# A grouped mixture of experts on one core: from units of 64 rows on two column groups to pipelined units of 32 rows on four

## The chip, the cores and the metric

The kernel runs on one core of a Trainium2 chip. The core has a matrix engine (TensorE, "PE" in the profile), three element-wise engines (VectorE "DVE", ScalarE "ACT", GpSimd "POOL"), a queue engine (SyncE, "SP") and 16 DMA engines that move data between the chip's main memory and the on-chip memory of 128 partitions. The metric is the device time of one execution in microseconds (us).

## The reference

One layer of a streaming encoder for 512 prompt rows and 128 sample rows of width 1024. Two token mixers come first; the part that is changed is the mixture of experts at the end, on 640 rows:

```
affinity = softmax(hf @ w_router)                       # 16 experts in 4 groups of 4
best_group = argmax over groups of the sum of the group's two highest (affinity + b_router)
top_idx = the two best experts inside best_group        # 1280 (row, expert) pairs in all
gates = affinity of the two, divided by their sum
for e in range(16):
    hidden = silu(hf @ w_gate[e]) * (hf @ w_up[e])      # 1024 -> 512
    y = y + gates[:, e] * (hidden @ w_down[e])          # 512 -> 1024
x = x + g2 * y                                          # g2: a row for each of 9 conditionings
```

All is float32. The weights of an expert are three matrices of 2 MB.

## The kernel before

The program is written engine by engine, with semaphores; nothing schedules it. Some 800 us of it compute the mixers, the norm and the router. Then VectorE makes, from one-hot matrices and a few matmuls, a list of **units**: each expert's rows are cut into pieces of UNIT = 64, the last one padded with spare rows, so that an expert of c rows has ceil(c / 64) units. The number of units of each expert is loaded into registers (`unit_n`), and each engine runs a loop over them, expert by expert.

A unit's 64 rows are held as 128 half rows: partition r is the first half of row r, partition 64 + r the second half. The work of a unit goes round all engines:

- POOL copies the unit's row numbers into `idx_in` (L782) and issues an indirect DMA, the **gather**, that fetches the 128 half rows of 2 KB into `hx` (L784).
- PE transposes `hx` (L1636, `turn_x`, four transposes) and DVE copies the result to `hxT` (L1598). PE then multiplies (L2149, `project`): the 64 rows are the weights that are loaded into the array, and 128 columns of the expert's matrix move through it. Two such matmuls, on columns 0 to 63 and 64 to 127 of the array, are two column groups. In float32 a matmul is two load-and-multiply pairs in the trace, so a unit has 128 pairs for the gate and up matrices.
- ACT takes silu of the gate part (L1122), DVE multiplies with the up part (L1610), PE transposes (L2154), DVE copies (L1612), and PE multiplies with the down matrix (L2160, 16 pairs of 512 columns). All of it is in two halves.
- ACT scales the result by the routing weight (L1125), POOL multiplies with the g2 rows that a second indirect DMA, the **scale gather** (L791), has fetched (L815), and POOL issues the **scatter** (L819), an indirect DMA that adds the 128 half rows to `out_y` in main memory.

`hx`, `yj` and `g2_rows` have one buffer each. The weights lie in nine buffers, three experts of three matrices, and SP fetches the matrices of expert e when those of expert e - 3 have been used (`gate_used`, `up_used`, `down_used`, L670). In main memory a matrix has its rows one after another, so a partition's share of gate or up comes in eight pieces of 2 KB and that of down in four of 4 KB.

Of the kernel before, what the change touches and what calls it, by code (L numbers as in the profile page):

```python
# [33 lines left out]
P = 128  # L34
# [27 lines left out]
UNIT = 64  # L62
UNITS = NE + 2 * TOK // UNIT
# [15 lines left out]
NCF = 5 * 128 + 16 + 16 + 2 * UNITS + 4 * NT + 4 + 16  # L79
# [9 lines left out]
def host_constants():  # L89
# [10 lines left out]
    cf[:, 528:544] = np.arange(16) // EPG  # L100
# [6 lines left out]
    cf[:, c:c + 2 * NT] = 128 * (token // 64)  # L107
    cf[:, c + 2 * NT:c + 4 * NT] = 2 * (token % 64)
    c += 4 * NT
    cf[:, c:c + UNITS] = UNIT * (1 + np.arange(UNITS))  # L110
    cf[:, c + UNITS] = 2 * (TOK + i % UNIT)
    cf[:, c + UNITS + 1:c + UNITS + 1 + P] = np.arange(P) % UNIT
    cf[:, c + UNITS + 1 + P] = i // UNIT
    cf[:, c + UNITS + 2 + P:c + UNITS + 18 + P] = (i[:, None] % 32) == np.arange(16)
# [24 lines left out]
def build(nc, a, o, scratch):  # L139

    ctx = ExitStack()
    with ctx:
# [52 lines left out]
        job_end, spare_row = view(at, UNITS), view(at + UNITS, 1)  # L195
        iota_p = view(at + UNITS + 1, P)
        row_half = view(at + UNITS + 1 + P, 1)
        sum_groups = view(at + UNITS + 2 + P, 16)
# [116 lines left out]
        g2_rows = view(O_TMP + 2048, HALF)  # L315
        yw = view(O_TMP + 2688, HALF)
        cond_row = view(O_TMP + 2048 + HALF, UNITS + TOK // UNIT + 2).bitcast(U32)
        idx_g2 = view(O_TMP + 2048 + HALF + UNITS + TOK // UNIT + 2, 1).bitcast(U32)
# [4 lines left out]
        found = view(rt + 330, 2 * NT * UNITS, "p (c j) -> p c j", j=UNITS)  # L323
        over = view(rt + 330, NE * 9, "p (e k) -> p e k", k=9)
        assert rt + 330 + 2 * NT * UNITS <= O_TMP + 7168
        ids = view(st, 2 * (UNITS + TOK // UNIT + 2), "p (j a) -> p j a", a=2).bitcast(U32)
        unit_n = view(st + 96, NE).bitcast(I32)
        unit_0 = view(st + 112, NE).bitcast(I32)
        idx_in, idx_out = (view(st + 128 + i, 1).bitcast(U32) for i in range(2))
        unit_w = view(st + 130, UNITS + TOK // UNIT)  # L330
        assert 130 + UNITS + TOK // UNIT <= 180

# [5 lines left out]
        hx = view(O_TMP, HALF)  # L338
        hxT = view(O_TMP + 512, HALF, "p (c r) -> p c r", r=P)
        sil = [view(O_TMP + 1024 + 128 * i, 128) for i in range(2)]  # L340
        hid = [view(O_TMP + 1280 + 128 * i, 128) for i in range(2)]
        hidT = [view(O_TMP + 1536 + 128 * i, 128) for i in range(2)]
        yj = view(33792, HALF)
# [11 lines left out]
        h2_halves, y_halves = (r.rearrange("r (h n) -> (r h) n", h=2) for r in (h2d, yd))  # L355
        mod_halves = modd.rearrange("c (h n) -> (c h) n", n=HALF)
# [189 lines left out]
        def read(key, ins):  # L546
# [4 lines left out]
         x1_ld,  h2_st0, h2_st1, g2_ld, entries_ready,  # L551
         ro_st0, ro_st1) = (
            sem(n) for n in "c_ld cb_ld c9_ld rows_ld m9_st0 m9_st1 rot_ld rows_st kb_st0 kb_st1 bc2_ld "
                            "x1_ld h2_st0 h2_st1 g2_ld entries_ready "
# [23 lines left out]
        yw_ready, yw_free = sem("yw_ready"), sem("yw_free")  # L578
        mod_st, x1_st, idx_g2_ready, cond_ready = sem("mod_st"), sem("x1_st"), sem("idx_g2_ready"), sem("cond_ready")
# [7 lines left out]
        idx_in_ready, idx_out_ready, hx_ld, x_full, hxT_ready = (  # L587
            sem(n) for n in "idx_in_ready idx_out_ready hx_ld x_full hxT_ready".split())
        gate_full, up_full, sil_done, hid_done, hT_full, hidT_done = (
            [sem(f"{n}{i}") for i in range(2)] for n in "gate_full up_full sil_done hid_done hT_full hidT_done".split())  # L590
        down_full, yj_ready, y_st = (sem(n) for n in "down_full yj_ready y_st".split())

        held = {e: sem(f"held_{e}") for e in ("act", "dve", "pe", "pool")}
        zeros_ready, zeros_st, y_all = sem("zeros_ready"), sem("zeros_st"), sem("y_all")
# [48 lines left out]
        def _(sp):  # L643
# [42 lines left out]
            sp.wait_ge(hx_ld, 16)  # L686
# [7 lines left out]
            sp.wait_ge(y_all, 1)  # L694
# [3 lines left out]
        def _(pool):  # L698
# [20 lines left out]
            for t in range(NT):  # L719
                pool.wait_ge(ro_ready, t + 1)  # L720
                if t == 0:
                    pool.wait_ge(zeros_ready, 1)
                    pool.dma_start(yd[TOK:TOK + UNIT, :], zeros[0:UNIT]).then_inc(zeros_st, 16)
# [38 lines left out]
            pool.dma_start(brb, a["b_router"].unsqueeze(0).broadcast_to([P, NE])).then_inc(y_st, 16)  # L762
# [17 lines left out]
            def gather(u, n):  # L780

                g.tensor_copy(idx_in, ids[:, u, 0:1].rearrange("p j a -> p (j a)")).then_inc(idx_in_ready, 1)  # L782
                hold(idx_in_ready, n)
                pool.indirect_dma_start(hx, None, h2_halves,  # L784
                                        bass.IndirectOffsetOnAxis(ap=idx_in, axis=0)).then_inc(hx_ld, 16)

            def gather_scale(u, n):

                g.tensor_copy(idx_g2, cond_row[:, u]).then_inc(idx_g2_ready, 1)
                hold(idx_g2_ready, n)  # L790
                pool.indirect_dma_start(g2_rows, None, mod_halves,  # L791
                                        bass.IndirectOffsetOnAxis(ap=idx_g2, axis=0)).then_inc(g2_ld, 16)

            gather(slice(0, 1), 1)
            pool.wait_ge(x_full, 1)
            gather(slice(1, 2), 2)
            pool.sem_inc(yw_free, 1)
# [3 lines left out]
            gather_scale(slice(0, 1), 1)  # L801
            pool.wait_ge(x1_st, 16 * NT)
            pool.wait_ge(zeros_st, 16)
            for e in range(NE):
                n = g.value_load(unit_n[0:1, e:e + 1], min_val=1, max_val=TOK // UNIT)
                at = g.value_load(unit_0[0:1, e:e + 1], min_val=0, max_val=UNITS - 1)
                with pool.Fori(0, n) as i:
                    u = at + i
                    hold(x_full, u + 2)
                    gather(bass.ds(u + 2, 1), u + 3)  # L810
                    hold(y_st, u * 16 + 16)
                    g.tensor_copy(idx_out, ids[:, bass.ds(u, 1), 1:2].rearrange("p j a -> p (j a)")).then_inc(idx_out_ready, 1)
                    hold(yw_ready, u + 1)
                    hold(g2_ld, u * 16 + 16)
                    g.tensor_tensor(yj, yw, g2_rows, ALU.mult).then_inc(yj_ready, 1)  # L815
                    hold(idx_out_ready, u + 1)
                    hold(yj_ready, u + 1)
# [4 lines left out]
            hold(y_st, (at + n) * 16 + 16)  # L822
            hold(hx_ld, (at + n) * 16 + 32)
            hold(g2_ld, (at + n) * 16 + 16)
            pool.sem_inc(y_all, 1)
            pool.wait_ge(rows_st, 160)
            pool.wait_ge(ro_st[0], 96)
            pool.wait_ge(ro_st[1], 64)
# [1398 lines left out]
```

## Time and profile before

| | before |
|---|---|
| median of 3 runs (lowest to highest) | 1164.35 us (1163.94 to 1165.84) |
| the profiled execution | 1164.23 us |
| its span, first to last instruction | 1162.4 us |
| PE busy | 1062.3 us (91%) |
| DVE, ACT, POOL busy | 376.1, 244.4, 216.9 us |
| mean granted TensorE clock | 0.967 of 2.4 GHz |

Time outside the span is 1.8 us. PE is busy nearly all the time, but a busy PE is not one at its peak, since its records overlap. What counts for this change is the last third of the span.

### The profile page before, as it was taken

What the parts mean: (1) busy time and instruction counts of PE and PEld (TensorE: products, weight loads), DVE (VectorE), ACT (ScalarE), POOL (GpSimd) and SP (SyncE); (2) the same over time, 40 slices, a digit from 0 to 9 for tenths busy, and PEclk for the clock granted to TensorE, in tenths of its full rate; (3) what the DMA queues carried; (4) which work ended last, traced back from release to release, by engine and by line L of the source; (5) the groups of instructions that cost most, each with busy time, mean ns of one, the idle gap of its engine ahead of it and who ended that gap; (6) DMA issues with size and microseconds to landing.
All of it is one profiled execution on the core that took longest, in us unless ns stands there. A gap on an engine that the chain in (4) does not pass through costs nothing.

```text
span 1162.4 us, 21817 instructions
## 1 busy us (share of the span) xinstructions
PE 1062.3 (91%) x8635; PEld 711.0 (61%) x8635; DVE 376.1 (32%) x885; ACT 244.4 (21%) x490; POOL 216.9 (19%) x306
## 2 busy tenths in 40 slices
PE   5999999998989989899999998956999999999993
PEld 4445764455745767677677753425677777767762
DVE  3100828967858646100000003344111111111110
ACT  5011232116755345200000001221110101101010
POOL 1000110201000000030000010011444444444443
PEclk9999999999989999999999999975999999999997
DMA  9543555336000257960210036067897997999972
GB/s 354 222 154 110 207 175 187 116 115 206 1 1 1 74 185 251 292 179 1 94 52 0 1 142 258 37 238 278 271 321 249 330 380 244 348 372 381 381 260 49
DMA packets 103699, 218.44 MB, mean 188 GB/s; under 512 B 9822, under 2 KB 18062, under 8 KB 103363
## 3 DMA queue, kind: packets, MB, share of 16 engines
q1 hardware_dynamic: 89888, 179.11, 42.9%
q0 software_dynamic: 13712, 38.19, 11.2%
q8 instruction: 55, 0.90, 0.3%
q14 instruction: 26, 0.21, 0.0%
q10 hardware_dynamic: 18, 0.04, 0.0%
HBM read 200.81 MB, written 16.51 MB: 187 GB/s over the span
## 4 chain that ended last, share of the span: by engine, by line
PE 80%; DVE 8%; ACT 4%; issue 3%; DMA 3%; SPq 1%; POOL 0%; DVEq 0%; ACTq 0%; POOLq 0%
PE ps L2149 18%; PE ps L2040 12%; PE ps L1693 10%; PE ps L2160 9%; PE ps L2051 6%; PE ps L2095 4%; PE ps L1721 3%; PE ps L1740 3%; PE ps L1636 2%; PE ps L1654 2%; DMA mem<-in_w_in 2%; DMA mem<-in_x_sample 1%; PE ps L2154 1%; PE ps L1822 1%; ACT mem L984 1%
## 5 line engine op out<-in xcount | busy, mean ns | idle before, releaser
L2149 PEld LDWEIGHTS ps<-mem 128*64 128x64 f32 x3584 | 199.4, 138 | 25.1 <-issue 21.8
L2149 PE MATMUL ps<-mem 128*64 128x128 f32 x3584 | 210.5, 276 | 2.5 <-DVE mem L1598 0.9
L2040 PE MATMUL ps<-mem 128*128 128x320 f32 x512 | 139.2, 432 | 1.1 <-DVEq L1396 1.1
L2040 PEld LDWEIGHTS ps<-mem 128*128 128x128 f32 x512 | 97.2, 190 | 41.7 <-issue 1.3
L1693 PE MATMUL ps<-mem 128*128 128x512 f32 (+1 forms) x320 | 113.3, 514 | 1.8 <-ACT mem L944 0.9
L2160 PE MATMUL ps<-mem 128*64 128x512 f32 x448 | 107.1, 597 | 4.2 <-DVE mem L1612 1.7
L1693 PEld LDWEIGHTS ps<-mem 128*128 128x128 f32 x320 | 54.1, 190 | 58.6 <-issue 58.6
L757 POOL TENSOR_TENSOR mem<-mem 128x320 f32<-128x320 f32 x16 | 13.7, 859 | 389.1 <-DVEq L1437 389.1
L1636 PE MATMUL ps<-mem 128*128 128x128 f32 x432 | 64.5, 287 | 17.5 <-DVE mem L1465 7.8
L1434 DVE TENSOR_TENSOR mem<-mem,ps 128x320 f32<-128x320 f32 x32 | 15.6, 488 | 192.8 <-PE ps L2051 192.8
L1610 DVE TENSOR_TENSOR mem<-mem,ps 128x128 f32<-128x128 f32 x56 | 16.1, 288 | 189.3 <-PE ps L2149 189.3
L2095 PE MATMUL ps<-mem 128*128 128x512 f32 x160 | 70.6, 596 | 2.1 <-POOL mem L757 2.1
L2051 PE MATMUL ps<-mem 128*128 128x320 f32 x256 | 70.3, 433 | 0.1
L1636 PEld LDWEIGHTS ps<-mem 128*128 128x128 f32 x432 | 51.5, 147 | 30.6 <-issue 13.2
L2051 PEld LDWEIGHTS ps<-mem 128*128 128x128 f32 x256 | 48.6, 190 | 20.7 <-issue 0.6
L1125 ACT ACTIVATE mem<-ps,mem 128x512 f32<-128x512 f32 x28 | 19.3, 688 | 183.7 <-PE ps L2160 183.7
L2160 PEld LDWEIGHTS ps<-mem 128*64 128x64 f32 x448 | 31.1, 136 | 40.4 <-issue 40.4
L1071 ACT ACTIVATE mem<-ps 128x320 f32<-128x320 f32 x32 | 14.0, 437 | 185.8 <-PE ps L2040 185.8
L2095 PEld LDWEIGHTS ps<-mem 128*128 128x128 f32 x160 | 29.8, 190 | 37.6 <-issue 37.6
L819 POOL DMA_INDIRECT out_y<-mem x28 | 45.4, 1622 | 27.1 <-POOL mem L815 18.5
L1612 DVE COPY mem<-ps 128x128 f32<-128x128 f32 x56 | 16.3, 292 | 94.5 <-PE ps L2154 94.5
L1246 DVE MAX8 mem<-mem 128x8 f32<-128x644 f32 (+3 forms) x65 | 41.0, 631 | 2.2
(301 smaller groups left out, 1241.0 us busy)
## 6 DMA issues: line engine op xcount, KB each, us to landing
mem<-in_w_exp_gate SPq DMA_DIRECT2D x16, 2048.0 KB, 15.1
mem<-in_w_exp_up SPq DMA_DIRECT2D x16, 2048.0 KB, 20.8
mem<-in_w_exp_down SPq DMA_DIRECT2D x16, 2048.0 KB, 23.9
mem<-in_w_ada SPq DMA_DIRECT2D x12, 2048.0 KB, 14.7
mem<-in_w_in SPq DMA_DIRECT2D x9, 2048.0 KB, 13.9
mem<-in_cache_b_k SPq DMA_DIRECT2D x8, 1024.0 KB, 5.6
mem<-in_cache_b_v SPq DMA_DIRECT2D x8, 1024.0 KB, 9.0
mem<-in_w_out SPq DMA_DIRECT2D x2, 2048.0 KB, 11.6
```

What stands on the lines that cost most here:

```text
L819: pool.indirect_dma_start(y_halves, bass.IndirectOffsetOnAxis(ap=idx_out, axis=0), yj, None, compute_op=ALU.add).then_inc(y_st, 16)
L1246: step(v.max(top8, sc))
L1636: last = tr(dst[:, P * k:P * k + P], b, ident)
L1654: last = mm(b[32 * j:32 * j + 32, 0:P], w, x_, start=(k == 0), stop=(k == KD), skip_group_check=True)
L1693: last = mm(b[:, 0:w], hT[:, k, P * t:P * t + P], slab_k[n][:, k, 0:w], start=(k == 0), stop=(k == KD - 1))
L1721: last = mm(b, hT[:, k, P * t:P * t + P], slab_k[n_qa][:, k, :], start=(k == 0), stop=(k == KD - 1))
L1740: last = mm(b[:, 0:320], slab_k[n][:, k, P * m:P * m + P], hT[:, k, 320 * h:320 * h + 320], start=(k == 0), stop=(k == KD - 1))
L2040: last = mm(b[:, 0:320], w[:, k, P * (m % 4):P * (m % 4) + P], hT[:, k, 320 * h:320 * h + 320], start=(k == 0), stop=(k == KD - 1))
L2051: last = mm(b[:, 0:320], slab_4[slab_no[s_] % NSLAB][:, k, P * m:P * m + P], rows_of[:, k, 320 * h:320 * h + 320], start=(k == 0), stop=(k ...
L2095: last = mm(b, mergedT[:, k, P * t:P * t + P], slab_k[sn][:, k, :], start=(k == 0), stop=(k == KD - 1))
L2149: last = mm(b[UNIT * h:UNIT * h + UNIT, 0:P], x_, w[:, k, 256 * h + P * c:256 * h + P * c + P], start=(k == 0), stop=(k == KD - 1), skip_g ...
L2160: last = mm(bank(7)[UNIT * n:UNIT * n + UNIT, :], hidT[c][:, UNIT * h:UNIT * h + UNIT], w[:, 2 * h + c, 512 * n:512 * n + 512], start=(c = ...
```

## The change

- **Units of 32 rows.** A unit's 32 rows lie as 128 quarter rows of 1 KB. An expert of c rows has max(2, ceil(c / 32)) units; where the total is odd, the last expert gets one more. `project` puts four matmuls on the four column groups of 32 (32 rows as the loaded weights, 128 columns moving), `down` four of 256 columns. There are two transposes of x and one of the hidden part in a unit, and no halves any more.
- **A pipeline over units.** PE's body of unit u is: gate of u, transpose of the hidden part of u - 1, up of u, transposes of x of u + 1, down of u - 1. The first unit of each expert stands ahead of that expert's loop, because its down belongs to the expert before.
- **Two buffers.** `hx`, `g2_rows` and `yj` are doubled. POOL runs one loop over pairs of units. ACT copies the gathered rows into `hx_turn` for the transposes. DVE does the two multiplications at the end in one instruction (`scaled_rows`); POOL has no arithmetic left but copies of two index columns.
- **Weights laid out by partition** on the host, so that a partition's 16 KB lie together and are one piece; experts are taken in an order that alternates the groups.

```diff
-UNIT = 64
-UNITS = NE + 2 * TOK // UNIT
+UNIT = 32
+NQ = P // UNIT
+UNITS = 2 * NE + 36
...
+ORDER = [EPG * (e % NG) + e // NG for e in range(NE)]
...
-                src = a[("w_exp_gate", "w_exp_up", "w_exp_down")[w]][0, e].rearrange("(k p) n -> p k n", p=P)
+                src = a[("w_exp_gate", "w_exp_up", "w_exp_down")[w]][ORDER[e]]
...
+            n = g.value_load(pairs[0:1, 0:1], min_val=1, max_val=PAIRS)
+            with pool.Fori(0, n) as i:
+                for j in range(2):
+                    hold(g2_ld[j], i * 16 + 16)
+                    hold(y_st[j], i * 16 + 16)
+                    pool.sem_inc(y_go, 1)
+                    g.tensor_copy(idx_out[j], ids[:, bass.ds(i + 2, 1), 1:3, j].rearrange("p r k -> p (r k)")).then_inc(idx_ready, 1)
+                    hold(hx_ready, i * 2 + j + 4)
+                    g.tensor_copy(idx_in[1 - j], ids[:, bass.ds(i + 2 + j, 1), 0, 1 - j]).then_inc(idx_ready, 1)
+                    hold(idx_ready, i * 4 + 2 * j + 2)
+                    gather(1 - j, idx_in[1 - j])
+                    hold(hx_ld[j], i * 16 + 48)
+                    pool.sem_inc(x_in, 1)
+                    hold(yj_ready, i * 2 + j + 3)
+                    pool.indirect_dma_start(y_quarts, bass.IndirectOffsetOnAxis(ap=idx_out[j][:, 1:2], axis=0), yj[j], None,
+                                            compute_op=ALU.add).then_inc(y_st[j], 16)
+                    gather_scale(j, idx_out[j][:, 0:1])
...
-                    for c in range(2):
-                        hold(gate_full[c], u + 1)
-                        s.activation(sil[c], bank(1 + 2 * c, 128), ACT.Silu).then_inc(sil_done[c], 1)
-                    hold(down_full, u + 1)
-                    hold(yw_free, u + 1)
-                    s.activation(yw, bank(7), ACT.Copy, scale=unit_w[:, bass.ds(u, 1)]).then_inc(yw_ready, 1)
+                    hold(gate_full, u + 1)
+                    s.activation(sil, bank(1, P), ACT.Silu).then_inc(sil_done, 1)
+                    hold(x_in, u + 3)
+                    hold(x_full, u + 2)
+                    copy_rows(bass.ds((u & 1) * QUART, QUART))
...
+            def unit(u, before=True):
+                if before:
+                    hidden_turned(u)
+                hold(sil_done, u + 1)
+                hold(up_full, u + 1)
+                v.tensor_tensor(hid, sil, bank(2, P), ALU.mult).then_inc(hid_done, 1)
+                hold(x_full, u + 2)
+                rows_turned()
+                if before:
+                    scaled_rows(u)
...
+            def unit(u, e, e_before):
+                hold(hxT_ready, u + 1)
+                if e_before is not None:
+                    hold(hid_done, u)
+                project(parts(e)[0], bank(1), gate_full)
+                if e_before is not None:
+                    turn_h()
+                project(parts(e)[1], bank(2), up_full)
+                hold(hx_ready, u + 2)
+                turn_x()
+                if e_before is not None:
+                    last_down(u, e_before)
...
+def by_partition(w, k):
+    w = np.asarray(w)
+    return np.ascontiguousarray(np.moveaxis(w.reshape(w.shape[:-2] + (k, P, w.shape[-1])), -3, -2))
```

PE's body of a unit, before (the loop of one expert; `ps` is the on-chip accumulator, `mem` the on-chip memory, and each MATMUL here is two pairs in the trace, the transposes one):

```order
L2173 UNCONDITIONAL_BRANCH
L2173 ISA
L2149 MATMUL ps<-mem 64x128 x48
L2154 MATMUL ps<-mem 128x128
L2149 MATMUL ps<-mem 64x128 x16
L2160 MATMUL ps<-mem 64x512 x4
L2154 MATMUL ps<-mem 128x128
L2138 ISA
L1636 MATMUL ps<-mem 128x128 x4
L2160 MATMUL ps<-mem 64x512 x4
L2173 REGISTER_ALU
L2173 COMPARE_AND_BRANCH
```

The same place of the changed kernel: an expert's first unit, and behind it the branch of the loop, in which the same rows stand a second time:

```order
L2190 REGISTER_ALU
L2203 MATMUL ps<-mem 32x128 x32
L2208 MATMUL ps<-mem 128x128
L2203 MATMUL ps<-mem 32x128 x32
L2190 REGISTER_ALU
L2195 MATMUL ps<-mem 128x128 x2
L2214 MATMUL ps<-mem 32x256 x16
L2249 UNCONDITIONAL_BRANCH
L2249 ISA
```

A unit of half the rows has as many projection matmuls as before and twice as many, of half the width, for down; the transposes fall from six to three.

POOL's body of a unit, before (`h_rows` are the normed rows, `mod_rows` the g2 rows):

```order
L782 COPY mem<-mem 128x1
L777 REGISTER_ALU
L784 DMA mem<-h_rows,mem 128x512
L777 ISA
L812 ISA
L812 COPY mem<-mem 128x1
L777 REGISTER_ALU
L815 TENSOR_TENSOR mem<-mem 128x512
L819 DMA out_y<-mem 1408x512
L789 ISA
L789 COPY mem<-mem 128x1
L791 DMA mem<-mod_rows,mem 128x512
```

And in the changed kernel, one of the two units of a loop pass:

```order
L833 ISA
L833 COPY mem<-mem 128x2
L795 ISA
L835 ISA
L835 COPY mem<-mem 128x1
L795 ISA
L799 DMA mem<-h_rows,mem 128x256
L795 REGISTER_ALU x2
L841 DMA out_y<-mem 2816x256
L802 DMA mem<-mod_rows,mem 128x256
```

The three DMAs of a unit are all still there, with quarter rows; one copy and the multiplication are gone, and the scale gather follows the scatter directly.

## Rows read from the trace of the kernel before

**Rows 1.** The page's first line.

```profile
span 1162.4 us, 21817 instructions
```

**Rows 2.** Window: length, busy PE PEld DVE ACT POOL, clock, DMA share, GB/s.

```profile
1060.00:1100.00 40.00, 39.33 (x522) 29.92 (x519) 5.85 (x16) 4.33 (x11) 18.62 (x24) 1.00 1.05 380
```

**Rows 3.** PE in order of time, one unit: start, length (us), line, count.

```profile
902.13 5.46 PE L2149 MATMUL ps<-mem 128*64 128x128 f32 x96
907.52 0.33 PE L2154 MATMUL ps<-mem 128*128 128x128 f32 x1
907.78 1.97 PE L2149 MATMUL ps<-mem 128*64 128x128 f32 x32
909.58 1.89 PE L2160 MATMUL ps<-mem 128*64 128x512 f32 x8
911.39 0.33 PE L2154 MATMUL ps<-mem 128*128 128x128 f32 x1
...
912.31 1.94 PE L2160 MATMUL ps<-mem 128*64 128x512 f32 x8
914.44 1.82 PE L2149 MATMUL ps<-mem 128*64 128x128 f32 x29 [0.19 <-issue]
```

**Rows 4.** Indirect DMAs out_y, h_rows: counts, issue ns, landing us, from 800 us on.

```profile
L819 POOL DMA_INDIRECT out_y<-mem x28: 1615/1620/1648, 821.3 to 1147.6; - x28
DMA to landing us min/median/max: 4.7/8.1/9.2
...
L784 POOL DMA_INDIRECT mem<-h_rows,mem x29: 974/982/1004, 803.1 to 1143.1; - x29
DMA to landing us min/median/max: 3.1/6.2/7.8
```

**Rows 5.** SP's waits from 790 us on: us in total, times, longest.

```profile
SPq L670 <- ACTq L1126: 164.5, 12, 28.6
```

**Rows 6.** PE in order of time, matmuls on four column groups.

```profile
252.11 2.17 PE L1654 MATMUL ps<-mem 128*32 128x128 f32 x72
...
257.11 2.13 PE L1654 MATMUL ps<-mem 128*32 128x128 f32 x67 [0.32 <-PE ps L1654]
260.90 0.41 PE L1654 MATMUL ps<-mem 128*32 128x128 f32 x5 [1.67 <-issue]
...
450.46 1.27 PE L1877 MATMUL ps<-mem 128*32 128x128 f32 x40
```

**Rows 7.** POOL in order of time, one unit.

```profile
900.25 0.18 POOL L782 COPY mem<-mem 128x1 uint32 x1 [2.98 <-PE ps L1636]
901.23 0.98 POOL L784 DMA_INDIRECT mem<-h_rows,mem  x1 [0.79 <-POOL mem L782]
...
905.52 1.62 POOL L819 DMA_INDIRECT out_y<-mem  x1 [0.92 <-POOL mem L815]
906.58 0.76 POOL L789 COPY mem<-mem 128x1 uint32 x1
908.14 1.03 POOL L791 DMA_INDIRECT mem<-mod_rows,mem  x1 [0.80 <-POOL mem L789]
```

**Rows 8.** DMA of 1060 to 1100 us, then of 16 to 26 us.

```profile
DMA packets 6190, 15.20 MB, mean 380 GB/s; under 512 B 247, under 2 KB 247, under 8 KB 6187
...
DMA packets 1904, 3.87 MB, mean 387 GB/s; under 512 B 21, under 2 KB 21, under 8 KB 1903
```

**Rows 9.** Start of the expert stage: DVE's lists, PE's last list matmul, first unit.

```profile
790.21 0.98 DVE L1554 TENSOR_TENSOR mem<-mem 128x360 bf16<-128x360 bf16 x2
...
796.68 4.48 PE L2132 MATMUL ps<-mem 128*128 128x36 f32 x20 [2.91 <-DVEq L1580]
...
802.94 8.19 PE L2149 MATMUL ps<-mem 128*64 128x128 f32 x96 [0.87 <-DVE mem L1598]
```

**Rows 10.** The end: PE's last matmuls, POOL's last scatter.

```profile
1141.95 1.94 PE L2160 MATMUL ps<-mem 128*64 128x512 f32 x8 [0.15 <-DVE mem L1612]
...
1147.60 1.62 POOL L819 DMA_INDIRECT out_y<-mem  x1 [1.19 <-issue]
```

More of the change, by code:

```diff
@@ L78 @@
 O_CF = O_H + 5120
[L79 removed]
+NCF = 5 * 128 + 16 + 16 + UNITS + 4 * NT + MOST + 4 + 16
 O_CB = O_CF + NCF
@@ L194, in build @@
         at += 4 * NT
[L195 to L198, printed above, removed]
+        job_end = view(at, MOST)
+        at += MOST
+        spare_row = [view(at + j, 1) for j in range(2)]
+        iota_p = view(at + 2, P)
+        row_quart = view(at + 2 + P, 1)
+        sum_groups = view(at + 3 + P, 16)
+        assert at + 19 + P == O_CB
         ident_b = bview(O_CB, 128)
@@ L322, in build @@
         sel_b = bview(rt + 290, 80, "p (t e) -> p t e", t=NT)
[L323 to L331, printed above, removed]
+        over = view(rt + 330, NE * (MOST - 2), "p (e k) -> p e k", k=MOST - 2)
+        assert rt + 330 + NE * (MOST - 2) <= O_TMP + 7168
         mw_at = [SLAB * (slab_no[("bra",)] % NSLAB), SLAB * (slab_no[("brb",)] % NSLAB), O_QB, O_QB + SLAB,
@@ L692, in _, with hold @@
                     expert_part(e, w)
-            sp.wait_ge(y_all, 1)
+            def hold(sm, val):
+                sp.wait_ge(sm, val)
+                sp.sem_inc(held["sp"], 1)
+            n = nc.sync.value_load(pairs[0:1, 0:1], min_val=1, max_val=PAIRS)
+            for j in range(2):
+                hold(y_st[j], n * 16 + 16)
+                hold(hx_ld[j], n * 16 + 48 - 16 * j)
+                hold(g2_ld[j], n * 16 + 16)
         @block.gpsimd
@@ L822, in _ @@
[L822 to L825, printed above, removed]
+            for j in range(2):
+                gather_scale(j, ids[:, 1, 1, j:j + 1])
+            pool.wait_ge(hx_ld[0], 32)
+            pool.sem_inc(x_in, 1)
+            pool.wait_ge(hx_ready, 3)
+            gather(0, ids[:, 2, 0, 0:1])
+            pool.wait_ge(hx_ld[1], 32)
+            pool.sem_inc(x_in, 1)
+            pool.wait_ge(x1_st, 16 * NT)
@@ L1615, in _ @@
+                at = v.value_load(unit_0[0:1, e:e + 1], min_val=2 if e else 0, max_val=UNITS - 1)
+                unit(at, before=e > 0)
+                if e:
+                    dve.sem_inc(down_used, 1)
+                with dve.Fori(1, n) as i:
+                    unit(at + i)
                 dve.sem_inc(up_used, 1)
+            hidden_turned(at + n)
+            scaled_rows(at + n)
         @block.tensor
@@ L2165, in _, with turn_h, down @@
-            pe.wait_ge(hx_ld, 16)
+            def turn_h():
+                tr(bank(5, P), hid, ident).then_inc(hT_full, 1)
+            def down(w):
+                for h in range(NQ):
+                    for n_ in range(NQ):
+                        last = mm(bank(7)[UNIT * n_:UNIT * n_ + UNIT, 0:QUART], hidT[:, UNIT * h:UNIT * h + UNIT],
+                                  w[:, h, QUART * n_:QUART * n_ + QUART], start=(h == 0), stop=(h == NQ - 1),
+                                  skip_group_check=True)
+                last.then_inc(down_full, 1)
@@ L2193 @@
+                with pe.Fori(1, n) as i:
+                    unit(at + i, e, e)
+            hold(hid_done, at + n)
+            turn_h()
+            last_down(at + n, NE - 1)
 _INS = ["x_prompt", "x_sample", "cache_a_k", "cache_a_v", "cache_idx_k", "cache_b_k", "cache_b_v", "c_prompt", "c_sample",
```

274 lines of the change are left out of this document (135 added, 139 removed).

## The prediction

> **What bounds the kernel now.** I first read the page's head: the span is 1162.4 us [rows 1], and the profiled execution took 1164.23, 1.8 us more and 0.1 below the median of the runs. Then the expert stage by windows: PE is busy 39.33 of 40 us at the full granted clock of 1.00 (2.4 GHz), while the DMA engines are as busy [rows 2]. Which of the two leads is told by the queue: SP's fetches of weights wait 164.5 us in all for ACT to be done with an expert [rows 5], so the buffers are full and DMA follows. PE in order of time shows a unit without a hole: from 902.13 to 914.44, 12.31 us [rows 3]. The stage runs from the first projection at 802.94 [rows 9] to the end of the last down at 1141.95 + 1.94 = 1143.89 [rows 10], 341 us. The scatter is issued 28 times [rows 4], so there are 28 units of 12.2 us on the mean.
>
> **How many units there will be.** Routing the fixed inputs by the reference gives 61, 72, 79, 140, 49, 114, 139, 106, 60, 74, 47, 69, 59, 78, 48 and 85 rows for experts 0 to 15. In pieces of 64 that is 28, as the trace counts. With max(2, ceil(c / 32)) it is 48, an even number, in the new order 2, 2, 2, 2, 3, 4, 3, 3, 3, 5, 2, 2, 5, 4, 3, 3. So 1792 padded rows become 1536, 14% less; but 28 rounds of the loop become 48, and each must fit into half the time. The change is worth something only if every engine of the round keeps to about 6 us.
>
> **PE's round.** The unit's 128 projection pairs now run on four column groups. The trace has this shape: 72 pairs take 2.17 us, 40 take 1.27, 5 take 0.41 [rows 6], so a further pair costs (2.17 - 0.41) / 67 = 26.3 to (2.17 - 1.27) / 32 = 28.1 ns; I take 27. The two-group pair costs (907.52 - 902.13) / 96 = 56.1 ns [rows 3]: half the rows in half the time, and no gain but the padding. Projections: 128 x 27 = 3.46 us. Down: eight pairs of 512 columns on two groups take 911.39 - 909.58 = 1.81 us [rows 3], 226 ns each; half the columns on four groups are a quarter, 54 to 57 ns, and 32 of them 1.77 us. The transpose of the hidden part costs 907.78 - 907.52 = 0.26 us; the five from 911.39 to 912.31 cost 0.92 with a wait for DVE's copy in it [rows 3]; two without that wait I put at 0.50. Sum 6.0 us, 48 x 6.0 = 288 us. Bounds: 5.7 (26.3 ns, turns hidden) and 6.3 (28.1 and 57 ns, 0.9 of turns): 274 to 303.
>
> One rule speaks against this. The Trainium skill (TensorE: Matmul & The Clock Gate, section "Wait — 56ns, not 53.3ns?") says that without hardware decoding the sequencer spends about 62 ns on each matmul; by that a unit's 160 would take 9.9 us and the stage 476. The trace disagrees: 72 in 2.17 us.
>
> **POOL's round.** Start to start: copy to gather 0.98 us, scatter to the next copy 1.06, copy to scale gather 1.56, the scale gather 1.03 [rows 7]. New order: first copy, second copy (0.2 and 0.2 with their waits passed), 0.98 to the gather, 0.98 for it and 0.3 for two waits, scatter 1.06 to 1.62, scale gather 1.03, and 0.55 because a copy behind an indirect DMA takes 0.76 instead of 0.18: 5.9 us, 283 in all; bounds 5.2 (the copy not delayed) and 6.6 (every issue at its full length), 250 to 317. POOL's loop also waits for the gather that it issued one round before. Two rounds are then one landing plus about 4.5 us: at the median of 6.2 [rows 4] 5.4 us a round, at the longest, 7.8, 6.15. The scatter's 8.1 has nearly two rounds.
>
> **DMA's round.** 13 experts of 6.29 MB are still to come when the stage starts, 81.8 MB, and a unit moves three times 131 KB, 0.39 MB. At the 380 GB/s of the saturated window, scatter dips included [rows 8], an expert takes 16.6 us and a unit's rows 1.03. The first fetch waits until expert 0 is used up, about 14.5 us in. The last matrix lands at 14.5 + 13 x 16.6 + 45 x 1.03 = 277 us; its gate and up came one matrix (5.5) earlier, so the last expert's 18 us end at 289. Pieces of 16 KB can make this shorter: pieces of 2 KB alone run at 387 [rows 8]; at 410 the end is near 270. Below 380 it is longer.
>
> **The sum.** Three chains of 288, 283 and 270 to 289 us share semaphores, the work is uneven (four experts of two units come first, and 2 x 6.0 us is less than the 16.6 that a fetch takes), so none runs undisturbed. I take 6.2 us a round, 3% over PE's own: 298 us, plus 2.5 for the first unit at the low clock (before, its 96 pairs took 8.19 us against 5.46 [rows 3, 9]), about 300. Start: the lists have 68 columns for 36, so the two products of 0.98 us [rows 9] and the comparison before them grow by 1.3; some eight small instructions at 0.2 stand ahead of the slot list; the list matmuls of 4.48 us [rows 9] must still end before PE's first transpose; and the copy ahead of the first gather goes. Together +3 (bounds 1 and 5), so the first projection is at 806. Drain: the last hidden transpose, copy and down are no longer hidden, +0.7. End: from the last matmul to the span's end are 1162.4 - 1143.9 = 18.5 us, of which ACT's scaling, POOL's product and a wait take 3.7 before the scatter goes out at 1147.60 [rows 10]; one VectorE instruction takes their place, about 0.9. So 15.7. Total 806 + 300 + 0.7 + 15.7 + 1.8 = **1124 us**, 3.5% less.
>
> **Rivals.**
> - *No chain disturbs another.* PE's 5.7 to 5.95 us is the round, DMA ends at 270 because of the longer pieces: stage 276 to 288, 1100 to 1112 us. Against it: POOL has next to no slack.
> - *Small transfers wait behind 16 KB pieces.* A gather lands after 3.1 us with DMA idle and up to 7.8 with weights streaming [rows 4], 4.7 us for the eight rows that each DMA engine moves. A 16 KB piece holds an engine for 16 KB / (387 / 16 GB/s) = 0.68 us, a 2 KB piece for 0.085. If each of a unit's 24 rows an engine waits for one piece, a unit takes 16 us while weights stream. Streaming takes 13 x 24 pieces x (0.68 + 0.08 for the row between) = 237 us; then 15 units fall into it, 33 outside at 6.0, and the stage is 435: 1259 us. Against it: eight waits of 0.085 are 0.7, not 4.7, so the wait in the trace is not one piece for one row but seems nearly fixed. The point that decides: no change is a stage of 340 us, 237 + (48 - 237 / q) x 6 = 340, so q = 7.7 us a unit while weights stream. Over that the kernel is slower than before; between 6.3 and 7.7 it is at 1140 to 1160. The Trainium skill (DMA: Bandwidth & Descriptors, section "Queues, rings and completion order") states that an engine takes turns between queues packet by packet; no row here shows how long a packet of weights will be.
> - *PE runs out of instructions.* After 211 pairs in a row PE stood still for 1.67 us with nothing to wait for [rows 6]. A unit has 163 pairs in 6 us, the same rate as there, and each expert's first two units are fresh code, 32 of the 48 in all. At 1.67 us for 211 pairs these lose 1.3 us each, 41 us: 1165, no change. Against it: it happened once. The Trainium skill (Runtime: NRT & Kernel Launch, section "Instruction fetch mechanics") says that instructions come in blocks of 16 KB and that a branch breaks the prefetch; before, a round into a new expert took 12.31 us, hardly more than the mean.
> - *Weights bound it outright.* With the scatter's quarter rows as dear as its half rows were, the mean falls below 350 GB/s: 14.5 + 233 + 50 + 12.5 = 310, 1134 us. This lies inside my range.
>
> **Chances.** My forecast, 1112 to 1140: 0.46. Undisturbed: 0.14. Small transfers delayed: 0.30, of which 0.13 between 1140 and 1160, 0.03 at no change, 0.14 slower. Starved of instructions: 0.10, of which 0.03 faster, 0.01 no change, 0.06 slower. So faster by over 0.2% (2.3 us, about what a measurement of this kernel can tell) 0.76, within it 0.04, slower 0.20. The likeliest case's own range is 1112 to 1140. For 8 in 10 I leave out 0.05 below and 0.15 above: 1100 to 1172 us.
>
> **What would show it.** Right: 48 scatters; four-group pairs at 26 to 28 ns, PE rounds near 6.2 us at clock 1.00, with waits that change between x rows, weights and POOL. Undisturbed: rounds under 5.95 and no PE waits. Small transfers delayed: gathers landing after 10 us or more while weights stream, POOL waiting on DMA, PE on ACT's copy of x, and a clock that falls. Starved: PE idle by "issue" inside the units. I am wrong at the root if the pairs cost 40 ns or more, if POOL's back-to-back indirect DMAs take over 2 us each, or if the start slips by 10 us.

## The result, and the profile after

The changed kernel takes 1207.13 us at the median of 4 runs (1205.71 to 1209.73), against 1164.14 us for the kernel before (1162.54 to 1165.84): a ratio of 1.0377, with a 95% interval of 1.0357 to 1.0397. It is 3.8% slower; forecast were 3.5% less.

The page of the changed kernel, its first line and the shares of the chain that ended last:

```profile
span 1205.7 us, 29967 instructions
...
PE 66%; DMA 14%; DVE 7%; issue 6%; ACT 4%; POOL 1%; SPq 1%; POOLq 0%; DVEq 0%; ACTq 0%
```

The span is 43.3 us longer than before [rows 1], and there is DMA and "issue" in the chain. Where the 43.3 us lie is told by PE's first projection and its last down (PE in order of time: start, length, line, tile, count, wait):

```profile
818.96 6.30 PE L2203 MATMUL ps<-mem 128*32 128x128 f32 x120 [1.21 <-DVE mem L1631]
...
1192.49 1.93 PE L2214 MATMUL ps<-mem 128*32 128x256 f32 x32 [1.49 <-DVE mem L1641]
```

Against 802.94 and 1143.89 before [rows 9, 10] that is: the stage starts 16.0 us later, lasts 375.5 us instead of 341.0 (+34.5), and what follows it takes 11.3 us instead of 18.5 (-7.2).

**The start.** The 16 us begin ahead of the lists and the units, in the output product of the mixers, where VectorE adds the rows of x. VectorE in order of time (start, length, its wait at the end); in the kernel before it waits for them until 702.60:

```profile
702.60 0.69 DVE L1445 TENSOR_TENSOR mem<-ps,mem 128x512 f32<-128x512 f32 x1 [17.37 <-DMA mem<-in_x_sample]
```

and in the changed kernel 10.1 us longer:

```profile
712.72 0.69 DVE L1469 TENSOR_TENSOR mem<-ps,mem 128x512 f32<-128x512 f32 x1 [28.75 <-DMA mem<-in_x_sample]
```

POOL issues these loads within 4 us of SP's issue of the first four matrices of the experts. The DMA view of 680 to 800 us (last number: us from issue to landing), before and then after:

```profile
mem<-in_x_prompt POOLq DMA_DIRECT2D x1, 2048.0 KB, 14.2
mem<-in_x_sample POOLq DMA_DIRECT2D x1, 512.0 KB, 15.5
```

```profile
mem<-in_x_prompt POOLq DMA_DIRECT2D x1, 2048.0 KB, 26.4
mem<-in_x_sample POOLq DMA_DIRECT2D x1, 512.0 KB, 26.9
```

Of the 16 us, 12.0 are there when the router's softmax begins (777.73 before, 789.77 after); the lists add 4.0.

**The stage.** Waits between 819 and 1195 us (total us, times, longest):

```profile
DVE mem L1641 <- POOLq L832: 81.4, 13, 9.3
...
POOL mem L833 <- DMA mem<-mod_rows,mem: 74.8, 17, 7.4
...
PE ps L2203 <- issue: 25.8, 29, 3.7
...
PE ps L2214 <- DVE mem L1641: 14.1, 7, 2.9
```

Two things are much larger here than before. POOL waits for the scale gather, 74.8 us in all (10.1 before), and behind POOL's signal (L832) VectorE, and behind VectorE PE, for 14.1 us. And PE stands still by "issue", which means that it waits for nothing that the profile shows: 37.0 us on all its lines in the stage, 0.6 before. PE's idle time in the stage is 52 us in all; it was 6. A place of the first kind, the engines mixed in order of time:

```profile
962.35 1.93 PE L2214 MATMUL ps<-mem 128*32 128x256 f32 x32
...
969.97 0.99 POOL L802 DMA_INDIRECT mem<-mod_rows,mem  x1 [0.30 <-issue]
...
975.79 0.44 PE L2195 MATMUL ps<-mem 128*128 128x128 f32 x2
977.93 0.18 POOL L833 COPY mem<-mem 128x2 uint32 x1 [6.97 <-DMA mem<-mod_rows,mem]
978.21 0.48 DVE L1641 SCALAR_TENSOR_TENSOR mem<-ps,mem 128x256 f32 x1 [8.20 <-POOLq L832]
...
979.14 3.22 PE L2214 MATMUL ps<-mem 128*32 128x256 f32 x32 [2.92 <-DVE mem L1641]
```

The scale gather that POOL waits for at 977.93 is that of its other buffer, issued at 964.69: 13 us. PE stands still for 2.92 us, and its next 32 pairs take 3.22 us instead of 1.93: a part of them runs at 1.2 GHz, the lower of the clock's two levels (the granted clock is 0.60 from 978 to 980 us and 0.55 from 980 to 982). A window of 20 us with the traffic at its fullest (length, busy PE PEld DVE ACT POOL, granted clock, DMA share, GB/s) shows both, PE busy for 17.09 us and a clock of 0.91:

```profile
840.00:860.00 20.00, 17.09 (x395) 12.72 (x383) 3.31 (x9) 1.39 (x4) 7.85 (x10) 0.91 1.03 406
```

Of the second kind, PE standing still in the middle of a row of matmuls:

```profile
889.08 0.78 PE L2203 MATMUL ps<-mem 128*32 128x128 f32 x17 [2.66 <-issue]
...
921.87 1.06 PE L2203 MATMUL ps<-mem 128*32 128x128 f32 x10 [3.68 <-issue]
```

A unit's gate or up projection has 64 pairs in a row, with no wait between them, and only 10 of the 64 stand behind the hole of 3.68 us. I call these holes. There are 13 over 0.3 us inside a row, 21.4 us in all.

### The profile page after: what moved, and what is told of

Read it like the earlier page. It is cut to its first block, busy times and chain, and to the rows that moved or that the text cites. A ratio compares the mean times of both kernels' runs of the same rounds, so it can differ in the third digit from the quotient of the medians.

```text
span 1205.7 us, 29967 instructions
## 1 busy us (share of the span) xinstructions
PE 1052.0 (87%) x12257; PEld 704.0 (58%) x12257; DVE 397.2 (33%) x943; ACT 245.1 (20%) x506; POOL 254.5 (21%) x351
## 4 chain that ended last, share of the span: by engine, by line
PE 66%; DMA 14%; DVE 7%; issue 6%; ACT 4%; POOL 1%; SPq 1%; POOLq 0%; DVEq 0%; ACTq 0%
PE ps L2092 11%; PE ps L2203 10%; PE ps L1745 9%; DMA mem<-mod_rows,mem 8%; PE ps L2103 6%; PE ps L2214 5%; PE ps L2147 4%; PE ps L1773 3%; PE ps L1792 3%; DMA mem<-in_x_sample 2%; DMA mem<-in_w_in 2%; PE ps L1688 2%; PE ps L1706 2%; DMA mem<-h_rows,mem 2%; PE ps L1874 1%
## 5 line engine op out<-in xcount | busy, mean ns | idle before, releaser
L2203 PE MATMUL ps<-mem 128*32 128x128 f32 x6144 | 199.5, 279 | 28.1 <-issue 25.8
L2203 PEld LDWEIGHTS ps<-mem 128*32 128x32 f32 x6144 | 174.3, 113 | 52.1 <-issue 42.1
L2214 PE MATMUL ps<-mem 128*32 128x256 f32 x1536 | 105.8, 416 | 23.3 <-DVE mem L1641 14.1
L2092 PEld LDWEIGHTS ps<-mem 128*128 128x128 f32 x512 | 97.2, 190 | 41.7 <-issue 1.3
L1745 PEld LDWEIGHTS ps<-mem 128*128 128x128 f32 x320 | 54.1, 190 | 58.6 <-issue 58.6
L2214 PEld LDWEIGHTS ps<-mem 128*32 128x32 f32 x1536 | 50.1, 117 | 62.5 <-issue 42.3
L841 POOL DMA_INDIRECT out_y<-mem x48 | 76.9, 1603 | 41.8 <-issue 23.4
L1641 DVE SCALAR_TENSOR_TENSOR mem<-ps,mem 128x256 f32 x48 | 23.2, 484 | 166.7 <-PE ps L2214 85.3
L1688 PE MATMUL ps<-mem 128*128 128x128 f32 x316 | 47.9, 295 | 29.6 <-DVE mem L1489 19.2
L799 POOL DMA_INDIRECT mem<-h_rows,mem x53 | 51.3, 968 | 71.9 <-POOL mem L835 29.8
L1688 PEld LDWEIGHTS ps<-mem 128*128 128x128 f32 x316 | 38.5, 151 | 42.7 <-DVE mem L1489 20.9
L2103 PEld LDWEIGHTS ps<-mem 128*128 128x128 f32 x256 | 48.6, 190 | 20.7 <-issue 0.6
L2147 PEld LDWEIGHTS ps<-mem 128*128 128x128 f32 x160 | 30.5, 195 | 38.5 <-issue 38.5
L1132 ACT ACTIVATE mem<-mem 128x256 f32 (+1 forms) x50 | 20.8, 417 | 156.1 <-PE ps L2195 112.1
L802 POOL DMA_INDIRECT mem<-mod_rows,mem x50 | 49.2, 984 | 15.2 <-issue 14.3
## 6 DMA issues: line engine op xcount, KB each, us to landing
mem<-in_w_ada SPq DMA_DIRECT2D x12, 2048.0 KB, 14.5
```

What stands on the lines that cost most here:

```text
L799: pool.indirect_dma_start(hx[j], None, h2_quarts, bass.IndirectOffsetOnAxis(ap=at, axis=0)).then_inc(hx_ld[j], 16)
L802: pool.indirect_dma_start(g2_rows[j], None, mod_quarts, bass.IndirectOffsetOnAxis(ap=at, axis=0)).then_inc(g2_ld[j], 16)
L841: pool.indirect_dma_start(y_quarts, bass.IndirectOffsetOnAxis(ap=idx_out[j][:, 1:2], axis=0), yj[j], None, compute_op=ALU.add).then_inc(y_ ...
L1688: last = tr(dst[:, P * k:P * k + P], b, ident)
L1745: last = mm(b[:, 0:w], hT[:, k, P * t:P * t + P], slab_k[n][:, k, 0:w], start=(k == 0), stop=(k == KD - 1))
L2092: last = mm(b[:, 0:320], w[:, k, P * (m % 4):P * (m % 4) + P], hT[:, k, 320 * h:320 * h + 320], start=(k == 0), stop=(k == KD - 1))
```

## The experiments

All stage lengths go from the first projection to the end of the last down, in each run's own trace.

| kernel | median us | ratio to before (95%) | stage us |
|---|---|---|---|
| changed | 1207.13 | 1.0377 (1.0357 to 1.0397) | 375.5 |
| old_layout | 1174.77 | 1.0116 (1.0077 to 1.0156) | 356.7 |
| before_16k | 1220.41 | 1.0514 (1.0473 to 1.0556) | 385.1 |
| x_first | 1188.05 | 1.0229 (1.0195 to 1.0263) | 369.6 |
| no_stream | 1144.50 | 0.9856 (0.9828 to 0.9884) | 311.0 |
| paired | 1133.41 | 0.9740 (0.9715 to 0.9766) | 315.3 |
| best1 | 1131.70 | 0.9723 (0.9694 to 0.9752) | 315.5 |
| before_x_first | 1159.79 | 0.9961 (0.9946 to 0.9976) | 341.1 |
| scale_first | 1203.69 | 1.0348 (1.0326 to 1.0371) | 368.3 |
| pieces16k | 1188.39 | 1.0227 (1.0203 to 1.0251) | 366.7 |
| pieces8k | 1137.67 | 0.9808 (0.9766 to 0.9850) | 321.6 |
| pieces4k | 1128.12 | 0.9704 (0.9683 to 0.9724) | 311.9 |
| no_scale16k | 1151.66 | 0.9906 (0.9873 to 0.9940) | 336.6 |

Theory 1 is the second rival of the prediction, small transfers behind long pieces; theory 2 blames POOL's own chain; theory 3 is the third rival, PE without instructions.

**old_layout.** Pieces of 2 and 4 KB, the rest as changed.

```diff
-                src = a[...][w]][ORDER[e]]
+                src = a[...][w]][ORDER[e]].rearrange("(k p) n -> p k n", p=P)
...
-        given[n] = by_partition(inputs[n][0], k)
+        given[n] = np.ascontiguousarray(inputs[n][0])
```

> The changed kernel with the weights in the old layout: pieces of 2 KB (gate, up) and 4 KB (down), everything else as changed. Theory 1 (small transfers share the DMA engines with the weights piece by piece and wait behind the long ones): the router's x rows land near 702 us again instead of 712.7, so the first projection comes at 807 instead of 819, and in the stage the waits for the scale gather (74.8 us in all, POOL at L833) mostly go; rounds of 6.2 to 6.6 us, time 1130 to 1160. Theory 2 (POOL's own chain of scatter, scale gather and wait is too long, whatever the pieces): at most the 12 us at the start come back, 1190 to 1197. Theory 3 (PE runs out of instructions): 1190 to 1207 also, with PE idle by issue inside the units.

1174.77 us. The first projection is back at 806.20, and POOL's wait for the scale gather is 2.5 us instead of 74.8, both as theory 1 has it. But the stage is 356.7 us, not 310: the holes are still there, 15 in a row of matmuls, 22.7 us, and 11 of them at the same pair of the program as 11 of the changed kernel's 13. One of them, PE in order of time:

```profile
901.25 1.73 PE L2203 MATMUL ps<-mem 128*32 128x128 f32 x54
905.29 0.62 PE L2203 MATMUL ps<-mem 128*32 128x128 f32 x10 [2.31 <-issue]
905.85 0.44 PE L2195 MATMUL ps<-mem 128*128 128x128 f32 x2
```

It is behind the 54th pair of the same unit as the hole of 3.68 us above. So the units of 32 rows, without the layout, cost 1.2%, and a second cause is at work.

**before_16k.** The kernel before with only the layout.

```diff
-                src = a[...][w]][0, e].rearrange("(k p) n -> p k n", p=P)
+                src = a[...][w]][0, e]
...
+        given[n] = by_partition(inputs[n], k)
```

> The kernel before with only the weights laid out by partition, in pieces of 16 KB. Theory 1: the x rows ahead of the router land 10 us later as they do in the changed kernel, first projection at 814 to 816 instead of 802.94; in the stage a round of 12.2 us leaves room for slower gathers, so 1174 to 1180. Theories 2 and 3: the layout by itself costs nothing, 1162 to 1166.

1220.41 us, 59 us over the kernel before, much more than theory 1 said. The first projection comes at 816.23 (+13.3), and the stage takes 385.1 us (+44). Waits of this kernel in the stage:

```profile
POOL mem L812 <- DMA out_y<-mem: 62.0, 13, 6.2
POOL mem L815 <- DMA mem<-mod_rows,mem: 61.7, 23, 6.9
```

In the kernel before these waits are 2.8 and 10.1 us. So the long pieces cost the kernel before 59 us, and the changed one 32 (against old_layout); with long pieces in both, the change to units of 32 rows saves 13 us. That the second buffers are what makes the difference isn't shown: without the holes the pieces of 16 KB cost 57 us (best1 and pieces16k, below).

**x_first.** SP lets the x rows pass.

```diff
             sp.wait_ge(merge_read, 1)
+            sp.wait_ge(x1_ld, 32)
             for w in range(3):
```

> The changed kernel, where SP waits for the x rows (x1_ld) before it fetches the first expert. Theory 1: 2.5 MB alone on the engines land in 7 us or so, near 692 us, 20 us earlier than now; DVE's first addition then comes when its other inputs are there, at 700 or before, and the clock does not fall there: first projection 12 to 18 us earlier, time 1189 to 1195. If the x rows are late for another reason: no change, 1205 to 1208. The stage itself stays as it is, 370 us.

1188.05 us, 19 less than the changed kernel; the first projection is at 803.48, 15.5 us earlier, near that of the kernel before, although the lists are 4.0 us longer. The sample rows land 8.9 us after their issue instead of 26.9. That settles the start: its 12.0 us were the x rows behind the weights, with the clock that fell meanwhile (0.72 from 700 to 720 us, against 1.00 before and in x_first). The stage hardly moves, 369.6 us.

**no_stream.** No weights on the DMA engines while the units run.

```diff
-            for e in range(3, NE):
-                for w, part_used in enumerate((gate_used, up_used, down_used)):
-                    sp.wait_ge(part_used, e - 2)
-                    expert_part(e, w)
...
-                    pe.wait_ge(w_ld[3 * (e % 3) + w], 16 * (e // 3 + 1))
+                    pe.wait_ge(w_ld[3 * (e % 3) + w], 16)
```

> The changed kernel without the fetches of experts 3 to 15: it multiplies with the weights of experts 0 to 2 all through, so the output is not that of the reference. Start as in the changed kernel (819 us). Theory 1: with no weights on the DMA engines gathers land after about 3 us, no wait for the scale gather, PE's 6.0 to 6.4 us are the round: stage 290 to 310, time 1123 to 1145. Theory 2: rounds of 7 us or more stay, 1170 to 1207. Theory 3: PE idle by issue in the units stays and the time is over 1160.

1144.50 us, a stage of 311.0. No hole over 0.3 us is left inside a row; what PE still loses by "issue" is 0.5 to 0.7 us, 15 times, at the first pair of an expert. PE in order of time:

```profile
916.14 1.94 PE L2210 MATMUL ps<-mem 128*32 128x256 f32 x32
918.66 1.96 PE L2199 MATMUL ps<-mem 128*32 128x128 f32 x64 [0.58 <-issue]
920.54 0.33 PE L2204 MATMUL ps<-mem 128*128 128x128 f32 x1
920.80 1.95 PE L2199 MATMUL ps<-mem 128*32 128x128 f32 x64
922.69 0.44 PE L2191 MATMUL ps<-mem 128*128 128x128 f32 x2
923.05 1.94 PE L2210 MATMUL ps<-mem 128*32 128x256 f32 x32
924.81 0.40 PE L2199 MATMUL ps<-mem 128*32 128x128 f32 x8
```

A unit is 924.81 - 918.66 = 6.15 us. 48 of them are 295 us, 8.6 stand between the experts, and the other 7 of the 311 are the first units at the low clock and the drain. Theory 2 falls: POOL's chain of issues fits into PE's round. Theory 3 in its first form falls too, since the instructions are the same; but that the holes go with the traffic gave it a new form, that PE's instructions themselves are late because the weights keep the DMA engines busy.

**paired.** The same columns with fewer instructions, on top of old_layout: gate and up lie in two buffers, and one moving operand with a step between them reads both.

```diff
+                lo, hi = sorted(mw_at[3 * (e % 3) + w] for w in range(2))
+                w = mem[:, lo:2 * hi - lo].rearrange("p (w s) -> p w s", w=2)
...
-                        last = mm(b[UNIT * h:UNIT * h + UNIT, 0:P], x_, w[:, k, P * h:P * h + P],
+                        last = mm(bank(1)[...].rearrange("p (w n) -> p w n", w=2), x_,
+                                  w[:, :, 512 * k + P * h:512 * k + P * h + P],
```

> The changed kernel with the old layout (as old_layout, 1174.8 us), and PE multiplies the gate and the up columns in one matmul of 256 moving columns instead of two of 128: the loaded rows are the same, so a unit has 64 projection pairs instead of 128 and 99 pairs in all instead of 163, for the same columns. In old_layout PE stood still 15 times inside a row of matmuls, where no semaphore can hold it, 22.7 us in all; without the weights' traffic never. Theory 3 in its new form (PE's next instructions have to be fetched over the DMA engines that the weights keep busy, and code of a new expert comes too late): with 40% fewer instructions these holes shrink to 5 to 11 us, the stage from 357 to 335 to 345 us, time 1150 to 1163. Rival (the holes are the weights being written into the memory that PE reads, or the matmuls themselves): 20 to 25 us of holes stay, 1168 to 1180.

1133.41 us: 41 us less than old_layout, and the stage 315.3. No hole is left in a row of matmuls. The same stretch of the program as above, PE in order of time:

```profile
904.18 1.94 PE L2221 MATMUL ps<-mem 128*32 128x256 f32 x32
906.66 1.93 PE L2209 MATMUL ps<-mem 128*32 128x256 f32 x32 [0.55 <-issue]
908.53 0.33 PE L2215 MATMUL ps<-mem 128*128 128x128 f32 x1
908.79 1.93 PE L2209 MATMUL ps<-mem 128*32 128x256 f32 x32
```

The weights' traffic is not less than in old_layout, it is denser (327 GB/s over the stage against 290). What fell is the traffic of the queue that the page names "instruction", in the window of 800 to 1210 us (packets, MB, share), in old_layout and in paired:

```profile
q8 instruction: 42, 0.69, 0.7%
```

```profile
q8 instruction: 27, 0.44, 0.4%
```

Before it was 20 packets, and 43 in no_stream, where there is no hole. So the holes need both, busy DMA engines and many instructions for each us of PE's work. That it is the fetch that is late is told by the packets' own times: each of the 13 holes of the changed kernel and of the 15 of old_layout ends 2.2 to 2.6 us after a packet of this queue has started. The hole of 3.68 us ends at 921.87; the queue has no packet from 915 to 919.5 us, and this one in the half us behind (DMA view of 919.5 to 920):

```profile
q8 instruction: 1, 0.02, 11.6%
```

The changed kernel has eight such packets in a row from 1056 to 1104 us, 6.6 to 7.4 us apart; the same eight follow each other after 3.5 to 5.6 us in no_stream. The Trainium skill (Runtime: NRT & Kernel Launch, section "Instruction fetch mechanics") says that an engine fetches its next 16 KB by DMA while it executes, and that the cost is mostly hidden; the first fits 0.69 MB / 42 = 16.4 KB a packet, the second held at these 163 pairs a unit only while no weights were under way.

The gain of 41 us is larger than the holes inside the rows (22.7 us): PE's idle time in the stage falls from 40.4 to 14.2 us and its busy time from 316.3 to 301.1. The holes ahead of a row's first matmul fell as well, from 14.5 to 7.4 us, and the clock, which in old_layout falls to 0.91 in five of the windows of 20 us between 820 and 1120 us, does so in one in paired.

**best1, before_x_first.** paired with x_first's wait; and that wait in the kernel before.

> The three repairs together: old layout, gate and up in one matmul, and SP waits for the x rows before the first expert's weights. If the causes add up: 12 to 16 us below paired, 1136 to 1150, faster than both kernels. If the start and the stage are not independent (weights that come later make the first experts wait): within 5 us of paired.

> The kernel before, where SP waits for the x rows before it fetches the first expert. The x rows land near 692 instead of 702 us. Theory 1: the kernel before already lost time there, DVE's first addition at 702.6 and PE behind it come 5 to 10 us earlier, 1150 to 1158. If something else sets that time: no change, 1160 to 1165.

1131.70 and 1159.79 us: 1.7 us (inside the two intervals) and about 3, not 10. With pieces of 2 KB the x rows landed at 702 us, and PE was busy with the output product until 707.6 anyway; only its wait of 2.75 us for VectorE there goes. What the wait was worth in x_first it was worth because of the long pieces. best1 shows what the change is without its two faults; a window in the middle of the stage:

```profile
960.00:980.00 20.00, 19.44 (x323) 10.36 (x319) 4.91 (x14) 2.50 (x7) 12.57 (x18) 1.00 1.06 376
```

PE and the DMA engines are full at once, as before [rows 2], with a unit every 6.08 us.

**scale_first.** Is it the order in POOL's queue?

```diff
+                    gather_scale(j, idx_out[j][:, 0:1])
                     pool.indirect_dma_start(y_quarts, ..., yj[j], None, compute_op=ALU.add).then_inc(y_st[j], 16)
-                    gather_scale(j, idx_out[j][:, 0:1])
```

> The changed kernel with 16 KB pieces, POOL issues the scale gather ahead of the scatter instead of behind it. If the scale gather is late because the scatter's rows stand ahead of it in the same queue: the 74.8 us that POOL waits for it at L833 fall below 30, PE's holes behind VectorE (14 us) and the low clock that follows go, 1180 to 1198. If only the 16 KB pieces delay it: the wait stays or moves to the scatter, 1202 to 1209.

1203.69 us, 3.4 less, and the two intervals overlap. The wait has only changed its name, from the scale gather to the scatter:

```profile
POOL mem L833 <- DMA out_y<-mem: 72.8, 15, 6.7
```

**pieces16k, pieces8k, pieces4k.** best1 with longer pieces; the weights by partition, a matrix in one, two or four transfers.

```diff
+                dst = mw[k].rearrange("p (k n) -> p k n", k=4 if w == 2 else KD)
+                some = dst.shape[1] // 4
+                for c in range(4):
+                    sp.dma_start(dst[:, some * c:some * c + some], src[:, some * c:some * c + some]).then_inc(w_ld[k], 16)
```

> best1 (1131.7 us) with the weights laid out by partition again, pieces of 16 KB. Theory 1 (each small transfer waits behind long pieces): POOL waits 50 to 90 us for scale gathers and scatters as in the changed kernel, PE behind it, 1150 to 1165. Rival: with the holes in the instructions gone, the faster weights count (400 to 409 GB/s against the 376 at which best1 keeps the DMA engines full from 840 to 1085 us) and the buffers of POOL hide the delay: 1118 to 1131.

> As pieces16k, but each matrix comes in two transfers of 8 KB for each partition. Theory 1: the delay goes with the length of a piece, half of what 16 KB costs, 1138 to 1150. Rival: 1118 to 1131 as with 16 KB.

> As pieces16k, but each matrix comes in four transfers of 4 KB for each partition; best1 has 2 KB for gate and up and 4 KB for down. Theory 1: 1130 to 1138, hardly more than best1. Rival: longer pieces help, 1122 to 1131.

1188.39, 1137.67 and 1128.12 us; the first is above both ranges. POOL's wait for the scale gather in the stage, for 16, 8 and 4 KB:

```profile
POOL mem L838 <- DMA mem<-mod_rows,mem: 76.0, 15, 7.7
```

```profile
POOL mem L841 <- DMA mem<-mod_rows,mem: 40.4, 25, 2.8
```

```profile
POOL mem L841 <- DMA mem<-mod_rows,mem: 5.1, 5, 1.9
```

The delay grows with the piece, but the time does not grow with it in a line: of the delay PE's down matmuls feel 1.5 us at 4 KB, 4.2 at 8 KB (a stage of 321.6 us) and 39.4 at 16 KB (366.7), as waits for VectorE behind POOL. And pieces16k is as slow as x_first, which differs from it by the pairs alone (1188.39 and 1188.05): with 16 KB, taking the holes away (19 of them inside rows in x_first, 25.1 us, none in pieces16k) gives nothing, since PE then waits for POOL's buffers: its wait for VectorE ahead of down is 9.9 us in x_first and 39.4 in pieces16k. pieces4k is the fastest kernel of this study, 3.0% faster than the kernel before (0.9683 to 0.9724), though its interval overlaps that of best1.

Something else changes with the pieces: SP's issue of a matrix takes 5.7 to 8.3 us in pieces4k (900 to 940 us), 0.8 to 1.4 in pieces8k and 0.33 in pieces16k, so with short pieces less weight data may stand ahead of the small transfers. Between 8 and 16 KB this is hardly the cause, as SP is hardly held up in either, and the wait still doubles; between 4 and 8 KB, and for the x rows at the start (SP's third and fourth matrix take 8.25 and 6.06 us to issue before, 0.33 and 0.53 after), the two are not separated. The Trainium skill (DMA: Bandwidth & Descriptors, section "Queues, rings and completion order") says that an engine drains a whole packet of one queue before it turns to the next; the order of these three agrees, though no row shows the packets of one engine in turn.

**no_scale16k.** pieces16k without the scale gathers of the loop.

```diff
-                    hold(g2_ld[j], i * 16 + 16)
+                    hold(g2_ld[j], 16)
...
-                    gather_scale(j, idx_out[j][:, 0:1])
```

> pieces16k (1188.4 us) without the scale gathers of the loop: the g2 rows of the first two units serve for all, so the output is not that of the reference. Each DMA engine then moves 16 small rows for a unit instead of 24. If the rows of POOL's queue take their turn one by one behind pieces of 16 KB, the queue is what a round is made of and its time goes with the rows: a third less, below PE's 6.1 us, so 1130 to 1145. If a round is made of the latency of one transfer (the gather that POOL waits for, 6.9 us at the median and 12.9 at most), the wait only moves to the gather or the scatter: 1165 to 1188.

1151.66 us, between the two. A third of the rows less gives 30 us of the 51 that lie between pieces16k's stage and best1's, so what stands in POOL's queue counts, though rows and transfers both fell by a third; but what is left is again a wait, now for the scatter:

```profile
POOL mem L838 <- DMA out_y<-mem: 84.7, 21, 7.0
```

That it is one piece for each row was not shown; how the delay divides between rows and transfers stays open.

## Why the prediction was wrong

- **The round of 6.2 us**, and with it the stage of 300 us, is the step that failed: the stage took 375.5 us, 7.8 a unit. Two things stood at nothing in it. POOL's round counted the issue of the scale gather (1.03 us) and no wait for its landing, and for the other landings it took those of pieces of 2 and 4 KB [rows 4]; with 16 KB POOL waits 74.8 us for the scale gather, and PE 14.1 us behind it. And PE's round had no time for the fetch of instructions, which is 21.4 us of holes inside rows. Each stood among the rivals, with the chances below.
- **The start** ("Together +3 (bounds 1 and 5)"). The lists were right, +4.0. What failed is that the step looked only at instructions that the change touches. The new layout also changes the fetches of the first four matrices, which share the engines with the x rows of the router: +12.0 us. A start that slips by 10 us was one of the prediction's own signs of being wrong at the root; it came 13 us after the forecast's 806.
- **The rival of the small transfers** (chance 0.30). It was set aside by the sentence "the wait in the trace is not one piece for one row but seems nearly fixed". That was read from a landing of 3.1 against 6.2 to 7.8 us [rows 4] with pieces of 2 and 4 KB only, from which neither can be told. With 16 KB the gather lands after 12.1 us at most, the scale gather of the stall above after 13. The turning point of 7.7 us a unit agrees in so far as the 40 units up to 1140 us, while weights stream, take 8.0 us each and the kernel is slower; but that figure has the instruction holes in it too.
- **Instructions** (chance 0.10, 41 us). Its mechanism was right, and the reason against it ("it happened once") was too weak: that one hole [rows 6] ends at 260.90, 2.75 us after a packet of the instruction queue starts, in a window (250 to 262 us) in which the DMA engines are 0.88 busy. That old_layout to paired is 41 us too is in part luck: the prediction had 1.3 us for each of 32 units, all inside the units, and the runs have 22.7 us of holes inside rows and the rest in other waits and in PE's busy time.
- **The rivals as alternatives.** Both came true, and the times of the two do not add up. From 16 KB and 163 pairs (1188.05, x_first) fewer pairs give 0.3 us the wrong way; shorter pieces alone leave 1174.77; both together give 1131.70. Whichever is left sets the round, so each repair alone looks weak.
- **PE's round** (6.0 us) is confirmed: 6.15 in no_stream, with (920.54 - 918.66) / 64 = 29 ns a pair instead of 27, and 6.08 in best1, whose projections are the paired ones. The **coupled round** of 6.2 us is 6.5 without weights (311 / 48) and 6.6 in best1; the 0.5 to 0.7 us at each expert's start are 8.6 us of that in no_stream and 7.5 in best1. The stage of 300 us was thus 10 to 15 too short even without the two faults.
- **DMA's round.** The long pieces do move faster, 392 to 406 GB/s in the changed kernel's fullest windows against 380 [rows 8], and it is worth nothing there: SP still waits 131.6 us in all for ACT to be done with an expert.
- **POOL's round** (5.9 us) fits into 6.08 in best1, where its loop follows PE. **The end** (15.7 us) was 11.3.

So 1124 us was the time of a kernel with neither fault, and best1 and pieces4k come near to it (1131.70 and 1128.12), in part by luck: in best1 a stage 15 us longer than forecast meets a start 1.3 us earlier and an end 4 us shorter.

## What to carry to other kernels

Long pieces in one queue can be paid for by small transfers in another, as here: before making the pieces of large transfers longer, list what small ones are under way at the same time, in all stages that share the engines, and how much slack their buffers leave. Halving the work of an instruction doubles the rate at which code must come; where the trace shows PE idle by "issue" inside a row of matmuls, see whether these holes end at a fixed distance behind packets of the instruction queue, and if so, make each matmul wider. And where two faults limit the same round, undo them together as well as one by one: here one alone gave 0 (x_first to pieces16k) or 32 us (changed to old_layout), and both gave 74 (changed to paired).

## What the runs showed of the hardware that was not expected

- Pieces of 4 KB moved the weights as fast as needed and delayed nothing that mattered (1128.12 us), 8 KB cost 9.6 us, 16 KB 60.3: not in a line. That the kernel's two buffers set the point where the price rises was not tested.
- PE lost up to 3.68 us in the middle of a row of matmuls, 11 times at the same pair of the program in the changed kernel and old_layout, and never with the DMA engines free of weights. Each such hole ends 2.2 to 2.6 us after the start of a 16.4 KB packet of the instruction queue.
- One matmul with a moving operand of two segments of 128 columns, 4,096 to 25,600 floats apart, costs no more than the same 256 columns in one piece: 32 pairs take 1.93 us in the projection as in down.
